# Encoder-block head: squares of x interleaved with the filter network, three root groups, eight channel scalings on ScalarE, filter words and two projections reordered

## What was changed

On ACT the squares of tiles 0, 1, 2, 4 and 6 stand between the network's steps, DVE squares 3, 5 and 7; one root covers tiles 0 to 7, one 8 to 11, one 12 to 15. DVE scales three rows of every four, ACT one. For batches 2 and 3 ACT scales channels j = 4 to 7 out of PSUM. The words of the network and their DMAs come behind the last scaling and the transform tables. PE does the first two projections whole, on banks 4 to 7 and 0 to 3, and then the time filters; ACT and DVE follow that order.

```diff
--- before.py
+++ after.py
@@ -177,4 +177,4 @@
 
-        eps_ok, x_sq, x_sd, x_std, x_rstd, x_nd, x_na, x_tr, h_ok = (
-            sem(n) for n in ("eps_ok", "x_sq", "x_sd", "x_std", "x_rstd", "x_nd", "x_na", "x_tr", "h_ok"))
+        eps_ok, x_sq, x_sd, x_std, x_rstd, x_nd, x_na, x_tr, h_ok, h_oa = (
+            sem(n) for n in ("eps_ok", "x_sq", "x_sd", "x_std", "x_rstd", "x_nd", "x_na", "x_tr", "h_ok", "h_oa"))
         f_tab, f_bias, f_mm, f_arg, f_rng, f_sin = (sem(n) for n in ("f_tab", "f_bias", "f_mm", "f_arg", "f_rng", "f_sin"))
@@ -239,4 +239,12 @@
         def normed(e, a):
-            e.wait_ge(x_nd, a // 2 + 1)
-            e.wait_ge(x_na, (a + 1) // 2)
+            if a:
+                e.wait_ge(x_na, (a + 3) // 4)
+            e.wait_ge(x_nd, a + 1 - (a + 3) // 4)
+
+        def scaled(e):
+            e.wait_ge(h_ok, 24)
+            e.wait_ge(h_oa, 8)
+
+        def group_of(a):
+            return 1 if a < 8 else a // 4
 
@@ -269,3 +277,3 @@
         def kbank(q, ch):
-            return bank(ch) if q == 0 and ch < 4 else bank(4 + ch % 4)
+            return bank(4 + ch % 4)
 
@@ -411,9 +419,2 @@
             e.dma_start(out=w4q, in_=fw4_d[:, 0:512]).then_inc(ld_w4, 16)
-            for t, words, ready in (((HA[0:64, :], HB[64:128, :]), word[0], 5), ((HA[64:128, :],), word[1], 7),
-                                    ((HB[0:64, :],), word[2], 8)):
-                e.wait_ge(h_lo, ready)
-                for half in range(2):
-                    for o in t:
-                        e.dma_start(out=o.rearrange("c (p b t) -> c p b t", p=2, b=2)[:, :, half, :],
-                                    in_=words[64 * half:64 * half + 64, :].rearrange("c (p t) -> c p t", p=2)).then_inc(h_wd, 16)
             e.wait_ge(st_d, 16)
@@ -445,2 +446,11 @@
                     e.dma_start(out=ftab(hs).rearrange("p k a f -> p (k a f)"), in_=ftab_d[hs - 8 * q]).then_inc(ld_ft[hs % 3], 16)
+                    if hs == 2:
+                        for t, words, ready in (((HA[0:64, :], HB[64:128, :]), word[0], 5), ((HA[64:128, :],), word[1], 7),
+                                                ((HB[0:64, :],), word[2], 8)):
+                            e.wait_ge(h_lo, ready)
+                            for half in range(2):
+                                for o in t:
+                                    e.dma_start(out=o.rearrange("c (p b t) -> c p b t", p=2, b=2)[:, :, half, :],
+                                                in_=words[64 * half:64 * half + 64, :].rearrange(
+                                                    "c (p t) -> c p t", p=2)).then_inc(h_wd, 16)
                     if hs == 8 * q + 2:
@@ -507,3 +517,5 @@
                 for i in range(4):
-                    if b:
+                    if b == 3 and i > 1:
+                        e.wait_ge(h_oa, 2 * i - 2)
+                    elif b:
                         e.wait_ge(h_ok, 8 * (b - 1) + 2 * i + 2)
@@ -520,3 +532,2 @@
                     e.wait_ge(h_wd, 128)
-                    e.wait_ge(h_ok, 32)
                 if ch == 0:
@@ -525,6 +536,5 @@
                         e.wait_ge(i_yh, 8 * q)
-                if 4 <= n < 8:
-
-                    e.wait_ge(u_ev, n - 3)
-                elif n >= 8:
+                if n < 4:
+                    e.wait_ge(u_ev, n + 1)
+                elif n >= 4:
                     e.wait_ge(k_ev, n - 3)
@@ -533,15 +543,2 @@
 
-            def u_first(half):
-                if half:
-                    e.wait_ge(h_ok, 32)
-                else:
-                    e.wait_ge(ld_wu, 16)
-                    e.wait_ge(f_arg, 6)
-                    e.wait_ge(h_ok, 16)
-                for r in range(4):
-                    m = group(bank(4 + r)[:, 256 * half:256 * (half + 1)],
-                              [(wu[:, 0, 0, j, :], hTr[:, j, r, 8 * half:8 * (half + 1)]) for j in range(8)])
-                    if half:
-                        m.then_inc(u_mm, 1)
-
             def u_proj(q, cc, w, rs=range(4)):
@@ -551,11 +548,12 @@
                         e.wait_ge(ld_wu, 16 * (q + 1))
-                        e.wait_ge(i_yh, 8 * q - 4)
+                        if q:
+                            e.wait_ge(i_yh, 8 * q - 4)
+                        else:
+                            e.wait_ge(f_arg, 6)
+                            scaled(e)
                     if n % 16 == 4:
                         e.wait_ge(ld_wv, 16 * (q + 1))
-                    if n < 8:
-
-                        e.wait_ge(k_ev, r + 1)
-                    else:
+                    if n >= 8:
                         e.wait_ge(u_ev, n - 3)
-                    group(bank(r), [(wu[:, w, cc, j, :], hTr[:, j, r])
+                    group(bank(4 + r if n < 4 else r), [(wu[:, w, cc, j, :], hTr[:, j, r])
                                     for j in range(8)]).then_inc(u_mm, 1)
@@ -735,13 +733,12 @@
             for q in range(4):
-                if q:
-                    u_proj(q, 0, 0)
-                else:
-                    u_first(0)
-                    u_first(1)
+                u_proj(q, 0, 0)
+                if q == 0:
+                    u_proj(q, 0, 1)
                 for ch in range(8):
                     time_filter(q, ch)
-                u_proj(q, 0, 1)
+                u_proj(q, *((0, 1) if q else (1, 0)))
                 for ch in range(8, 16):
                     time_filter(q, ch)
-                u_proj(q, 1, 0)
+                if q:
+                    u_proj(q, 1, 0)
                 u_proj(q, 1, 1)
@@ -867,6 +864,9 @@
 
+            order = (0, 1, 2, 4, 6, 8, 9, 10, 11, 12, 13, 14, 15)
+
             def square(a):
+                n = order.index(a)
                 e.wait_ge(ld_x[a], 16)
-                if a > 4:
-                    e.wait_ge(x_sq, a - 4)
+                if n:
+                    e.wait_ge(x_sq, n)
                 e.activation(out=junk, in_=xs(a), func=AF.Square, accum_out=ss_sb[:, a:a + 1]).then_inc(x_sq, 1)
@@ -875,6 +875,5 @@
                 if a == 0:
-                    e.wait_ge(x_sd, 4)
+                    e.wait_ge(x_sd, 3)
                     e.wait_ge(eps_ok, 1)
-                else:
-                    e.wait_ge(x_sq, b - 4)
+                e.wait_ge(x_sq, b - 3)
                 e.activation(out=rs_sb[:, a:b], in_=ss_sb[:, a:b], func=AF.Sqrt, bias=epsc[:, 0:1],
@@ -883,3 +882,3 @@
             def norm(a):
-                e.wait_ge(x_rstd, a // 4 + 1 if a < 14 else 5)
+                e.wait_ge(x_rstd, group_of(a))
                 if a >= 8:
@@ -888,4 +887,11 @@
 
+            def gain(b):
+                for j in range(4, 8):
+                    e.wait_ge(x_tr, 4 * b + j // 2 + 1)
+                    e.activation(out=hT[:, j, 512 * b:512 * (b + 1)], in_=bank_bf(j // 2)[:, 512 * (j % 2):512 * (j % 2 + 1)],
+                                 func=AF.Copy, scale=gn_sb[:, j:j + 1]).then_inc(h_oa, 1)
+
             e.wait_ge(eps_ok, 1)
             e.activation(out=fbf_sb[:, 0:1], in_=epsc[:, 0:1], func=AF.Sin).then_inc(f_tab, 1)
+            square(0)
             filt_arg(0)
@@ -893,3 +899,5 @@
             filt_sin(0)
+            square(1)
             filt_sin(1)
+            square(2)
             filt_arg(2)
@@ -897,19 +905,13 @@
             filt_sin(2)
-            filt_sin(3)
             square(4)
+            filt_sin(3)
+            square(6)
             filt_arg(4)
             filt_arg(5)
-            square(5)
             filt_sin(4)
             filt_sin(5)
-            square(6)
-            std(0, 4)
+            std(0, 8)
             norm(1)
-            norm(3)
-            square(7)
-            std(4, 8)
-            square(8)
             norm(5)
-            norm(7)
-            for a in range(9, 12):
+            for a in range(8, 12):
                 square(a)
@@ -918,10 +920,9 @@
             norm(9)
-            norm(11)
             square(13)
-            std(12, 14)
             square(14)
             square(15)
-            std(14, 16)
+            std(12, 16)
             norm(13)
-            norm(15)
+            gain(2)
+            gain(3)
 
@@ -1101,14 +1102,24 @@
             for q in range(4):
+                if q == 0:
+                    u_evac(q, 0, 0)
+                    u_center(q, 0, 0)
                 for ch in range(8):
                     decay(q, ch)
-                u_evac(q, 0, 0)
-                u_center(q, 0, 0)
-                for ch in range(8, 16):
-                    decay(q, ch)
+                if q:
+                    u_evac(q, 0, 0)
+                    u_center(q, 0, 0)
+                    for ch in range(8, 16):
+                        decay(q, ch)
                 u_evac(q, 0, 1)
                 u_center(q, 0, 1)
+                if q == 0:
+                    for ch in range(8, 16):
+                        decay(q, ch)
+                    u_evac(q, 1, 0)
+                    u_center(q, 1, 0)
                 for ch in range(8, 16):
                     negate(q, ch)
```

(84 more changed lines are left out.)

## The computation

```python
def rms_norm(x, g):
    y = x * rsqrt(mean(x * x, axis=-1) + 1e-6)
    return y * g

h = rms_norm(x, g_norm)                       # x: (8, 2048, 1024)
proj = h @ w_in + b_in
uc = centred_short_conv(hy_in, conv_w, conv_b)  # 3 taps along the sequence
x0, x1, v = split(uc)
# implicit filters: three sine layers of width 64 over 2048 positions
h1 = sin(fr * (z @ w1 + b1)); h2 = sin(fr * (h1 @ w2 + b2)); h3 = sin(fr * (h2 @ w3 + b3))
k = (h3 @ w4) * decay                         # k_fwd, k_bwd
v = bidir_long_conv(v * x1, k_fwd, k_bwd, hyena_d)
out_h = (v * x0 * silu(hy_z)) @ w_hyena_out
out_p = (multiscale_pool_mixer(pl_in) * silu(pl_z)) @ w_pool_out
x = x + (gates[0] * out_h + gates[1] * out_p) @ w_out
return rms_norm(x, g_final)
```

## Baseline

| what | value |
|---|---|
| time, median of 3 runs | 999.68 us (999.44 to 999.7) |
| profiled execution | 997.66 us, span 996.1 us (slowest core, core 5) |
| cores' spans | 991.9 to 996.1 us |
| busy | PE 938.2 us (94%), DVE 674.2 (68%), ACT 430.2 (43%), POOL 68.8 (7%) |
| chain that ended last | PE 67%, DVE 17%, issue 9%, ACT 3%, DMA 2% |
| granted PE clock, 30 to 53 us, core 5 | 0.65 |
| granted PE clock, 54 to 56 us and from 56 us on, core 5 | 0.70 and 1.00 |
| ACT's root for tiles 0 to 3 starts | 28.85 us |
| ACT's two row scalings of tiles 1 and 3 | 2.19 us from 29.57 us |
| filter words at HA and HB (POOL goes on) | 54.99 us |
| PE reaches the pool weights of the first quarter | 102.99 us |

### Its profile

How to read it: one execution, slowest core, us unless ns; L and a number is a source line. 1 busy time by engine, 2 the same in 40 slices (tenths; PEclk the granted TensorE clock), 3 DMA queues, 4 the chain that set the end, 5 groups by cost and what they waited for, 6 DMA issues and landing times.

```text
span 996.1 us, 15754 instructions; the slowest of 8 cores (991.9 to 996.1 us)
## 1 busy us (share of the span) xinstructions
PE 938.2 (94%) x5628; PEld 540.7 (54%) x5628; DVE 674.2 (68%) x827; ACT 430.2 (43%) x645; POOL 68.8 (7%) x107
## 2 busy tenths in 40 slices
PE   4399999989999999999999999999999999999997
PEld 1364687534578734468764447874444444444443
DVE  3878699977779996869999686999412221121476
ACT  3967524417833534663351874353211212112243
POOL 1000000000000000000000000000000002333300
PEclk9689999999999999999999999999999999999999
DMA  8932210673221087031037421108992216022197
GB/s 273 217 101 37 70 44 22 186 153 95 33 80 44 3 228 188 16 70 64 22 113 190 115 42 44 64 2 219 224 254 43 43 28 142 1 41 44 44 290 258
DMA packets 34623, 103.27 MB, mean 104 GB/s; under 512 B 3246, under 2 KB 6062, under 8 KB 32499
## 3 DMA queue, kind: packets, MB, share of 16 engines
q1 hardware_dynamic: 21651, 78.67, 25.2%
q0 software_dynamic: 12896, 23.60, 15.2%
HBM read 109.06 MB, written 15.73 MB: 125 GB/s over the span
## 4 chain that ended last, share of the span: by engine, by line
PE 67%; DVE 17%; issue 9%; ACT 3%; DMA 2%; DVEq 0%; ACTq 0%; SPq 0%
PE ps L488 65%; DVE s_AR L1459 2%; DVE s_AR L1314 2%; DVE s_AR L1428 2%; DMA out<-s_PW 1%; DVE s_AR L1439 1%; DVE s_AR L1451 1%; DVE s_AR L1441 1%; DVE s_AR L1450 1%; ACT s_AR L985 1%; PE ps L500 1%; DVE s_AR L1420 1%; DVE s_AR L1304 1%; PE ps L573 1%; DVE s_AR L1418 1%
## 5 line engine op out<-in xcount | busy, mean ns | idle before, releaser
L488 PE MATMUL ps<-s_AR 128*128 128x256 bf16 (+1 forms) x2304 | 350.9, 310 | 11.4 <-DVE s_AR L1459 10.5
L488 PEld LDWEIGHTS ps<-s_AR 128*128 128x128 bf16 x2304 | 225.3, 98 | 125.6 <-issue 19.6
L488 PE MATMUL ps<-s_HT,s_AR 128*128 128x512 bf16 (+1 forms) x1056 | 233.2, 374 | 1.1 <-DVE s_AR L1508 1.1
L488 PE MATMUL ps<-s_HT,s_PW 128*128 128x512 bf16 x768 | 170.3, 379 | 0.0
L488 PEld LDWEIGHTS ps<-s_HT,s_AR 128*128 128x128 bf16 x1056 | 103.8, 98 | 119.5 <-issue 1.5
L488 PEld LDWEIGHTS ps<-s_HT,s_PW 128*128 128x128 bf16 x768 | 74.9, 98 | 85.4
L1314 DVE SCALAR_TENSOR_TENSOR s_AR<-s_AR,s_par 128x1536 f32<-128x1536 f32 x80 | 99.1, 1281 | 24.9 <-ACT s_AR L1016 13.6
L1516 DVE TENSOR_TENSOR s_AR<-ps,s_AR 128x512 bf16<-128x512 f32 x32 | 22.1, 692 | 89.7 <-PE ps L488 89.7
L1523 DVE TENSOR_TENSOR s_AR<-ps,s_AR 128x512 f32<-128x512 f32 x32 | 22.1, 692 | 88.4 <-PE ps L488 88.4
L1304 DVE TENSOR_TENSOR s_AR<-ps,s_AR 128x512 bf16<-128x512 f32 x64 | 41.2, 690 | 33.2 <-PE ps L488 32.9
L1158 ACT ACTIVATE s_AR<-ps,s_par 128x512 f32<-128x512 f32 x32 | 22.0, 687 | 88.6 <-DVE s_AR L1523 78.3
(11 more groups left out here) (126 smaller groups left out, 1018.6 us busy)
## 6 DMA issues: line engine op xcount, KB each, us to landing
s_AR<-ftab SPq DMA_DIRECT2D x32, 512.0 KB, 3.4
s_AR<-itab SPq DMA_DIRECT2D x16, 1024.0 KB, 12.3
s_AR<-x_tiles SPq DMA_DIRECT2D x16, 512.0 KB, 13.7
s_PW<-x SPq DMA_DIRECT2D x16, 512.0 KB, 7.4
out<-s_PW SPq DMA_DIRECT2D x15, 512.0 KB, 5.2
s_PW<-w_in POOLq DMA_DIRECT2D x12, 512.0 KB, 10.2
s_AR<-w_in POOLq DMA_DIRECT2D x8, 512.0 KB, 16.3
yhs<-s_AR SPq DMA_DIRECT2D x4, 1024.0 KB, 6.1
```

Of the source, the lines that this page charges most:

```text
L488: last = e.matmul(out, lhsT=l, rhs=r, start=(start and i == 0), stop=(stop and i == len(pairs) - 1))
```

## Measured

The edit hardly moved the run time (-0.18%).

The changed kernel took 997.67 us (median of 22 runs; 999.37 for the kernel before in 22 runs beside it). The ratio of the two is 0.9982, interval 0.9976 to 0.9989: 1.8 us less, between 1.1 and 2.4. The medians are of all executions, the ratios leave out those in which the cores of one die ran at a clearly lower clock. The profiled execution took 997.12 us, with a span of 995.5 us on its slowest core (core 4; core 5 in the trace of before) and spans of 991.2 to 995.5 us.

A forecast was written before the change was run, and what follows sets the result against it. The prediction took PE as busy nearly without a gap behind the head, with ACT the limit in the head; 1.3 us (head) plus 1.6 us (first quarter) less 0.2 took 999.7 to 997.0 us, range 995.0 to 999.6.

The forecast's parts named there:

- the outcome to which I gave the highest chance: Whole kernel: faster by over 0.2%, chance 0.57; within 0.2% had 0.33 and slower 0.10.
- ACT limits the head, and the first projection starts 1.3 us earlier: Head: ACT almost never idle; whole projection waits for last channel scalings near 51.8, half projection began at 53.12; 1.3 us gained.
- the three squares that were to leave ACT's stretch behind the first root: Head, ACT: three squares of 1.05 us (with their sums 1.25) come earlier, in gaps of the network.
- The clock stays low for the first microseconds of the projection either way: Start of the first projection on PE: low clock in its first microseconds before and after the change; no size given.
- the strongest way to a slower kernel: Before first projection: squares delay sines, half clock 5 us more, costing 2.5 us; late words 2 us more: 1001.5 us.
- DVE finishes early in the first quarter, so the two waits of PE at the transposes of u, 0.5 and 1.1 us, go: 1.6 us gained: First quarter: DVE convolves while PE projects, last products near 99 us instead of 102.4; both waits go, 1.6 us.
- 0.2 us for new waits: Whole sum: allowance of 0.2 us for new small waits, set against the 2.9 us off.
- The words arrive near 60 us, PE needs them near 67: Filter network's words, moved late: arrive near 60 us, before PE needs them near 67.
- the sum: Head and first quarter: 1.3 + 1.6 = 2.9 us off, less 0.2 for new small waits: 2.7 us.

## Review

### Why the prediction was nearly right, and which step failed

I predicted 997.0 us, 2.7 us less than before; measured were 997.67 us and a ratio of 0.9982, 1.8 us less (1.1 to 2.4). The direction was right; the size was too large, and a gain of under 0.2%, as measured, was not the outcome to which I gave the highest chance.

**The main cause of the gain is the lighter load of ACT in the head.** In the kernel before, ACT set the pace of the batches of transposes: 18.28 us from its first root to its last, 13.74 after the change. DVE's last product of the first quarter, for which PE waits, came 195.06 us after the start of the network in the kernel before and at 192.46 us in the changed one. A kernel with the new head alone, whose words are split and sent early as before and whose first quarter has the old order, had it at 192.48 us. Its ratio of times was 0.9971 (0.9959 to 0.9983), no worse than the 0.9982 of the change. With the channel scalings back on DVE as well, the last product came at 192.67 us and the ratio was 0.9968 (0.9956 to 0.9980). Its first projection started 1.9 us earlier than in the kernel before. So the gain comes from the squares between the network's steps, the fewer roots and the row scalings moved to DVE, taken together; no run splits these three. As they stand in the changed kernel, the eight channel scalings on ACT, the late words and the two projections ahead of the filters add nothing that these runs can see. With the first projection in two halves they did give something: DVE's last product came at 191.15 us, 1.3 us earlier than with the new head alone, though the ratio of 0.9962 (0.9949 to 0.9974) overlaps that of 0.9971.

About 0.6 us of the 2.6 us at the last product is not the work that was moved. It comes from two short stops of DVE that every kernel with the new head lacks; the last section tells what is known of them.

Point by point:

- *ACT limits the head, and the first projection starts 1.3 us earlier.* Right. It started 1.5 us earlier (43.10 against 44.60 us). The transposes themselves ended 3.5 us earlier, but the whole projection waits for the last channel scaling, as the prediction said; it stood 1.81 us behind the last transpose. With the projection in halves again in the changed kernel, it started 2.05 us earlier still, and the ratio was 0.9962 (0.9949 to 0.9974). Two sizes in this step were off: of the three squares that were to leave ACT's stretch behind the first root only one did (nine became eight), and a channel scaling took ACT 0.68 us, 0.60 in a row, where the prediction had 0.5.
- *The clock stays low for the first microseconds of the projection either way.* Not so on most cores, but it cost little. In the profile after, the granted clock was already 1.00 (2.4 GHz) when the first projection began on six of the eight cores, and stayed there on five; on core 0 it was 1.00 from 50 us on. From the first projection to the first time filter four cores took 13.81 us, one 14.0, and three 15.5 to 17.0; the longest was core 4, whose granted clock was 0.50, the 1.2 GHz level, from 50 to 56 us. So the clock at half for some 5 us more, which the prediction named as the strongest way to a slower kernel, came true on one core. Against the shortest core the mean loss was 0.9 us; in the kernel before it was 0.6 us. The Trainium skill, page "TensorE: Matmul & The Clock Gate", section "What's actually happening", says that the number of slow matmuls at a start varies between runs of one kernel. The trace shows such a difference between the cores of one execution: the same instructions took 3.2 us longer on core 4 than on core 0.
- *DVE finishes early in the first quarter, so the two waits of PE at the transposes of u, 0.5 and 1.1 us, go: 1.6 us gained.* **This is the step that failed.** DVE did finish early (at 99.5 us, 99 predicted) and both waits went. But 0.34 us came ahead of the first cosines and 0.75 us more ahead of the first sines (0.99 instead of 0.24), so 1.1 of 1.6 us were given back within 18 us, where the prediction allowed 0.2 us for new waits. The sines wait for a chain: last transposes of u, copies and centre tap on ACT, convolution of x0 (5.07 us) and the combination of the cosines on DVE. That chain starts when PE reaches the second set of transposes, however short PE's waits inside them are: from there to the first sines it was 11.67 us before (100.66 to 112.33, core 5) and 11.50 us after (99.83 to 111.33, core 4). With the old head and only the new order behind it (two whole projections ahead of the time filters), the same two waits were gone and the same two new ones there, and the ratio was 1.0015 (1.0006 to 1.0024), slower. With the convolution put behind the combination of the cosines, the wait at the sines went and the sines came 0.97 us earlier, but DVE's first combination of the sines, behind the convolution, started no earlier; PE waited 0.8 us longer for DVE at the inverse, and the ratio stayed at 0.9984.
- *The words arrive near 60 us, PE needs them near 67.* No wait, as predicted, but with much less room than the 7 us. By the time at which POOL went on, they arrived at 61.8 to 65.3 us, by core, and the first filter started at 65.2 to 68.0 us. Between the two were 0.7 us (core 5) to 4.8 us (core 4). With the new head and the late words but the old order, the filters waited 6.3 to 7.5 us and the kernel took 1004.71 us, ratio 1.0052.
- *What the sum left out.* DVE's chain, from its first combination of the sines to its last product, took 84.43 us instead of 85.03. Counted from the start of the network, 1.5 us of the head, about 0.5 us net in the middle and this 0.6 us make the 2.6 us at the last product. That this is near the 2.7 us of the prediction is luck: the 0.6 us were not foreseen, and they stand in for most of what the failed step lacks. The time fell by 1.8 us. In the two profiles the stretch from the last product to the end was 0.9 us longer after the change (792.6 against 791.7 us, mean of the cores). The clock dips described below differ by more than that between executions, and these are single executions, so the rest is not accounted for.

### What to carry to other kernels

When several engines share a head, count the work of each between two successive releases of the bottleneck engine, and move what stands there on the slowest of them; here 4.5 us off ACT's stretch, with the words out of DVE's way, ended the transposes 3.5 us earlier; with the words early as before, 2.9 us off that stretch ended them 2.0 us earlier. Before a removed wait is put into a sum, follow what its engine waits for next: if that hangs on a chain which starts at the same place, the wait comes back there. And if one edit bundles several, test each against the whole: here the new head carried the gain, the new order alone cost 1.5 us, and going back to a first projection in halves was worth 2 us more.

### What the runs showed of the hardware

**A wait of 2 to 3 us can bring the clock down behind it.** At the end of a quarter PE waits for DVE. The timeline of PE in the kernel before, 200 to 210 us, core 5, has this wait:

```profile
204.23 5.95 PE L488 MATMUL ps<-s_AR 128*128 128x512 bf16 x19 [3.02 <-DVE s_AR L1459]
```

The windows of the same core show the granted clock behind it (columns: window, length, busy time of PE, PEld, DVE, ACT, POOL, clock, DMA share, GB/s):

```profile
188.00:190.00 2.00, 2.00 (x11) 0.88 (x9) 2.00 (x3) 0.87 (x2) 0.00 (x0) 1.00 0.96 271
204.00:206.00 2.00, 1.77 (x7) 0.76 (x8) 2.00 (x4) 1.29 (x2) 0.00 (x0) 0.84 0.37 130
206.00:208.00 2.00, 2.00 (x6) 0.76 (x5) 2.00 (x4) 0.00 (x0) 0.00 (x0) 0.50 0.03 6
```

On core 1 of the same kernel a wait of 2.08 us had such a dip behind it; on core 2 of the changed kernel the clock stayed at 1.00 behind a wait of 2.64 us. A dip costs about 1.65 us: from one quarter's first cosines to the next one's (second quarter to third), cores 5 and 7 with a dip took 164.8 us and cores 4 and 6 without one 163.1. Which quarters of which cores have one differs between cores and executions. Single runs of the kernel before lay between 997.0 and 1001.0 us; how much of that is the dips was not measured.

**A third level of the clock.** On cores 0 to 3 of the kernel before, and not on 4 to 7, the clock was 0.81 for 6 to 8 us in each quarter. Core 1:

```profile
188.00:190.00 2.00, 2.00 (x9) 0.82 (x8) 2.00 (x3) 0.59 (x2) 0.00 (x0) 0.81 1.01 288
```

The Trainium skill, page "TensorE: Matmul & The Clock Gate", section "Seeing it yourself", tells of a limit at 13/16 of the clock for a die once three of its cores run dense matmuls, held while the load lasts. The level agrees (0.81). In these two profiles its duration does not: all cores are about 94% busy on PE, and the level was there for 6 to 8 us of a quarter on one die in one of them, and on no core in the profile after.

**Short waits of DVE that come and go with the head.** In the kernel before, DVE's products carry two extra stops in the first quarter. The timeline of DVE, 118 to 205 us, core 3:

```profile
128.28 1.23 DVE L1430 TENSOR_TENSOR s_AR<-s_AR 128x1024 f32<-128x1024 f32 x1 [0.46 <-DVE s_AR L1428]
...
198.63 1.23 DVE L1450 TENSOR_TENSOR s_AR<-s_AR 128x1024 f32<-128x1024 f32 x1 [0.47 <-DVE s_AR L1441]
```

The kernel with the old head and the new order has the same two; in every kernel with the new head the timeline marks no stop at these two instructions, and the stretch is 0.6 us shorter. The place in the instruction stream fits. Counting DVE's rows of the trace from 0, semaphore instructions included, the two products are rows 315 and 443, 128 apart, on all eight cores and in both kernels with the old head. A third such stop of these two kernels (0.46 us where the others have 0.10) is at row 1211, seven times 128 behind row 315. In the kernel with the new head, early words, old order and all channel scalings on DVE, the products are two rows further on and have no stop; but there row 699, three times 128 behind row 315, has one on all eight cores, where the kernels with the old head stop for 0.24 us. Its timeline of DVE, 318 to 322 us, core 3:

```profile
320.35 0.69 DVE L1409 TENSOR_TENSOR s_AR<-ps,s_AR 128x512 f32<-128x512 f32 x1 [0.59 <-DVE s_AR L1461]
```

So these 0.6 us seem to hang on where the program's instructions fall, and not on what the head does. No run moved the instructions and nothing else, so this is not shown, and what happens at such a row stays open.
